# A decoder layer on eight cores: the last output-weight chunk loaded in two halves, two load orders loosened, the last head's fillers reordered

**Profiler page.** The page is one execution under the profiler, slowest core; times in us unless marked ns, Lnnn a source line. Parts: engine busy times, 40 slices in busy tenths (PEclk is TensorE's granted clock), DMA queues, the critical chain, the costliest instruction groups (busy, mean ns, idle before and its releaser), DMA issues.

```text
span 1658.7 us, 27591 instructions; the slowest of 8 cores (1647.0 to 1658.7 us)
## 1 busy us (share of the span) xinstructions
PE 1612.6 (97%) x11126; PEld 1006.3 (61%) x11126; DVE 482.2 (29%) x737; ACT 269.7 (16%) x461; POOL 95.8 (6%) x136
## 2 busy tenths in 40 slices
PE   4999999999999997999999999999999999999997
PEld 2788877455555553444444444444444478888996
DVE  0062100156556564981111111111111101120248
ACT  0211111244444431341000000000000000000000
POOL 3100000000000010000010010000000000001000
PEclk9999999999999998999999999999999999999999
DMA  9999654236544798555467485444444254444553
GB/s 147 152 176 178 121 101 76 46 57 87 78 70 70 144 166 181 171 150 106 76 99 124 77 128 95 77 76 77 77 76 77 50 203 71 71 71 72 82 135 153
DMA packets 138614, 175.90 MB, mean 106 GB/s; under 512 B 54483, under 2 KB 85715, under 8 KB 136956
## 3 DMA queue, kind: packets, MB, share of 16 engines
q0 software_dynamic: 63168, 114.30, 43.9%
q1 hardware_dynamic: 75324, 59.85, 14.0%
HBM read 265.31 MB, written 23.11 MB: 174 GB/s over the span
## 4 chain that ended last, share of the span: by engine, by line
PE 93%; DMA 6%; DVE 1%; POOL 0%; issue 0%; ACT 0%; DVEq 0%; POOLq 0%; ACTq 0%
PE psf L338 66%; PE psf L1131 19%; DMA ring<-winv 3%; DMA woc<-wout 2%; PE psf L386 2%; DMA xTo<-xTo 1%; PE psf L852 1%; PE psf L679 1%; PE psf L680 1%; PE psf L703 0%; PE psf L706 0%; PE psf L705 0%; PE psf L704 0%; PE psf L1013 0%; PE psf L810 0%
## 5 line engine op out<-in xcount | busy, mean ns | idle before, releaser
L338 PE MATMUL psf<-x1T,gu 128*128 128x512 bf16 x2816 | 608.4, 379 | 0.4 <-ACT sgt L1040 0.4
L338 PEld LDWEIGHTS psf<-x1T,gu 128*128 128x128 bf16 x2816 | 275.3, 98 | 332.1 <-issue 0.8
L1043 DVE TENSOR_TENSOR hTa<-psf,sgt 128x512 bf16<-128x512 f32 x64 | 44.3, 692 | 386.7 <-PE psf L338 376.5
L338 PE MATMUL psf<-xTo,ring 128*128 128x512 bf16 x640 | 153.6, 379 | 0.0
L1040 ACT ACTIVATE sgt<-psf 128x512 f32<-128x512 f32 x88 | 52.5, 597 | 532.8 <-PE psf L338 530.9
L338 PE MATMUL psf<-xTh,ring 128*128 128x512 bf16 x512 | 127.1, 379 | 0.0
L1131 PE MATMUL psf<-wdB,hTa 128*128 128x256 bf16 x1024 | 117.0, 273 | 0.0
L338 PE MATMUL psf<-ring,xTh 128*128 128x256 bf16 x1024 | 112.3, 273 | 0.0
L338 PEld LDWEIGHTS psf<-ring,xTh 128*128 128x128 bf16 x1024 | 100.2, 98 | 11.8
L1131 PEld LDWEIGHTS psf<-wdB,hTa 128*128 128x128 bf16 x1024 | 99.9, 98 | 11.4
L338 PE MATMUL psf<-woc,ocatT 128*128 128x512 bf16 x384 | 87.1, 387 | 9.3 <-DMA woc<-wout 9.3
(11 more groups left out here) (153 smaller groups left out, 1389.5 us busy)
## 6 DMA issues: line engine op xcount, KB each, us to landing
gu<-wgu POOLq DMA_DIRECT2D x44, 1024.0 KB, 9.0
wdB<-wd POOLq DMA_DIRECT2D x16, 704.0 KB, 14.6
wdA<-wd POOLq DMA_DIRECT2D x12, 704.0 KB, 14.8
xTh<-xTh POOLq DMA_DIRECT2D x8, 1024.0 KB, 50.9
ring<-winqk POOLq DMA_DIRECT2D x8, 1024.0 KB, 11.5
woc<-wout POOLq DMA_DIRECT2D x8, 1024.0 KB, 18.6
Y<-x1d SPq DMA_DIRECT2D x8, 1024.0 KB, 15.3
vd<-vst SPq DMA_DIRECT2D x96, 64.0 KB, 8.4
```

The source lines that it names most:

```text
L338: return [(lambda e, ps, k=k: e.matmul(ps, lhsT=lhs(k), rhs=rhs(k), start=(k == 0), stop=(k == n - 1))) for k in range(n)]
L1043: S.op("dve", lambda e: e.tensor_tensor(out=hT_ap(f_, slice(tb * 512, (tb + 1) * 512)), in0=ps, in1=sgt[tb][:, :], op=ALU.mult), reads=[bn ...
```

**Old kernel.**

- time, median of 3: 1662.28 us (1659.66 to 1663.72)
- profiled execution, its own time: 1660.4 us
- its span on the slowest core (core 3): 1658.7 us
- spans of the 8 cores: 1647.0 (core 7) to 1658.7 us (core 3)
- TensorE matmul (PE) busy: 1612.6 us, 97%
- VectorE (DVE), ScalarE (ACT), GpSimd (POOL) busy: 29%, 16%, 6%
- chain that ended last: PE 93%, DMA 6% (of it `woc<-wout` 2%)

**Task.**

```python
hcat = x @ w_in[l]                                    # (2, 4096, 4608)
q_d, k_d, v_d, u_sg, v_sg, q_m = jnp.split(hcat, cuts, axis=-1)
o_dil = dilated_mixture_attn(heads(q_d), heads(k_d), heads(v_d), rel_bias)
o_sg  = spatial_gating(gelu(u_sg), gelu(v_sg), sg_ln_g[l], sg_ln_b[l], w_spatial[l], b_spatial[l])
o_mem = memory_cross_attn(q_m, mem, w_mem_kv[l])
mix = jnp.concatenate([o_dil, o_sg, o_mem], axis=-1) @ w_out[l]   # 2048 x 2048
x = layer_norm(DEEPNORM_ALPHA * x + mix, ln1_g[l], ln1_b[l])
f = (silu(x @ w_gate[l]) * (x @ w_up[l])) @ w_down[l]
x = layer_norm(DEEPNORM_ALPHA * x + f, ln2_g[l], ln2_b[l])
```

**Patch.** The first half of chunk 3 (in the buffer of `ring0`) is issued at the start of head 6, the second (`ring1`) at the start of head 7; before, both were issued at the start of head 7. Chunk 1 no longer waits for `xc0`. Chunk 2 waits for the last head's `Vt4` and `T4`, no longer for `Vt16` and `T16h`; the second half of chunk 3 waits for none of them, but stands behind chunk 2 in the queue. The fillers of tiles 0 and 1 run as 14, 14, 1 and 1 products.

```diff
+        class Parts(Stream):
+            def __init__(self, parts):
+                self.parts, self.i, self.done = parts, 0, 0
+            def emit(self, n):
+                while n > 0 and self.i < len(self.parts):
+                    g, k = self.parts[self.i]
+                    m = min(n, k - self.done)
+                    run_mms(g, m)
+                    n -= m
+                    self.done += m
+                    if self.done == k:
+                        self.i, self.done = self.i + 1, 0
...
+        def load_wo_half(i, after=()):
+            S.dma("pool", cast_dma(woc[3][:, 8 * i:8 * i + 8, :],
+                                   d_wout.ap()[3].rearrange("p (k c) -> p k c", c=512)[:, 8 * i:8 * i + 8, :]),
+                  f"s_wo3{i}", after=after, writes=[f"wo3{i}"])
...
-                 (3, ["xTh1"], ["wo1"], lambda: load_wo(1, ["xc0_0"])), (4, ["xTh0"], ["wo2"], None),
-                 (8, ["ring0", "ring1"], ["wo3"], None)]
+                 (3, ["xTh1"], ["wo1"], lambda: load_wo(1)), (4, ["xTh0"], ["wo2"], None),
+                 (8, ["ring1"], ["wo31"], None)]
...
+            if h == 6:
+                S.alias(["ring0"], ["wo30"])
+                load_wo_half(0)
...
-                stream = Stream([wo0_group(t) for t in range(8)])
+                ws = [wo0_group(t) for t in range(8)]
+                stream = Parts([(ws[0], 14), (ws[1], 14), (ws[0], 1), (ws[1], 1)] + [(g, 15) for g in ws[2:]])
...
-                    for c in (2, 3):
-                        load_wo(c, ["Vt4", "T4", "Vt16", "T16h"])
+                    load_wo(2, ["Vt4", "T4"])
+                    load_wo_half(1)
...
-                             OCA + [f"wo{c}"], evac)
+                             OCA + ([f"wo{c}"] if c < 3 else ["wo30", "wo31"]), evac)
```

More of the change, by code:

```diff
@@ L335, in left @@
                 return sum(len(g.mms) - g.pos for g in self.groups[self.i:])
+        class Parts(Stream):
[10 more added lines that the diff above has]
+                        self.i, self.done = self.i + 1, 0
+            def left(self):
+                return sum(k for _, k in self.parts[self.i:]) - self.done
         def acc_mms(lhs, rhs, n=16):
@@ L1091, in build_program @@
         load_gu(5)
-        S.alias(["wo3", "xr0", "xr1", "xr0b", "xr1b", "ln_b", "xb0", "xb1"], ["wd0", "wd1"])
+        S.alias(["wo30", "wo31", "xr0", "xr1", "xr0b", "xr1b", "ln_b", "xb0", "xb1"], ["wd0", "wd1"])
         S.alias(OCX, Yn(0))
```

**After the run.** The kernel needs nearly the same time, 0.29% more.

The kernel after took 1667.55 us (median of 8) against 1660.88 us before (median of 8): ratio 1.0029, 95% interval 1.0018 to 1.0040, so 0.3% slower where 0.8% faster was forecast. The profiled execution took 1667.6 us and spans 1658.2 to 1666.1 us on its cores (before 1647.0 to 1658.7). All rows of after are of its slowest core, core 0; those of before are of core 3.

The account below looks back on a forecast made before the run. It took TensorE as the limit until tile 0's output projection, then its wait for chunk 3. Removing 9.3 us of waiting and 2.6 us of lower clock, about 12 us, it took 1662.3 less 12 to 14: 1649 us, range 1645.5 to 1654.

Parts of the forecast that it names:

- the late wait: Output projection of token tile 0: TensorE's 9.3 us standstill until chunk 3 lands, on the slowest core, would go.
- 2.6 us of lower clock: The 15 early products behind the chunk 3 gap lost about 2.6 us to a lower clock; this would go too.
- The step that chunk 2 leaves near 590: Head 7: chunk 2 and chunk 3's second half leave once Vt4 and T4 are there, near 590, landing near 620.
- The danger that was named: Head 7: earlier weights crowd value loads, TensorE stalls some 10 us, chunk 3 still comes late; about 1670 us.
- the whole slower side: Whole kernel: slower by over 0.3%, given a chance of 0.03.
- the floor of the cores: All cores: the fastest waits only 1.6 us for chunk 3 and spans 1647.0; without the wait all reach about 1646.
- the interleaved fillers: Tile 0 fillers: the new order brings nothing; the piece waiting 2.1 us for oc6 is emitted at the same place.

**Why the prediction was wrong.**

**The main cause.** The forecast was about 12 us faster, 1649 us. Loading half of chunk 3 at the start of head 6 took the late wait for that chunk away, as forecast. But letting chunk 1 go without waiting for xc0, behind that half and chunk 0, held back Vt16 of head 6: three loads on SyncE's queue, 768 KB together, the values that the last units of head 6 read. TensorE stood still for them for 11.2 us in the middle of head 6 on the slowest core (3.3 to 12.9 us by core). Both parts are needed for that stall, and a third part of the change, the loosened wait of chunk 2, makes a stall of its own where chunk 1 is not early:

| first half of chunk 3 | chunk 1 | chunk 2 | time, ratio to before (95%) | where TensorE waits for loads between 540 and 665, slowest core |
|---|---|---|---|---|
| late, fillers as before | after xc0 | after all values | 1 (kernel before) | chunk 3: 9.3 us |
| early | early | loosened | 1.0029 (1.0018 to 1.0040), kernel after | Vt16 of head 6: 11.2 us |
| late | early | loosened | 0.9956 (0.9939 to 0.9973) | values of head 7: 3.2 and 1.5 us |
| early | after xc0 | loosened | 1.0007 (0.9995 to 1.0018) | Vt16 of head 7: 11.6 us |
| early, but behind Vt16 of head 6 | early | loosened | 0.9994 (0.9983 to 1.0006) | head 7: first values 8.5 us, chunk 0 1.6 us |
| early | early | after all values | 1.0020 (1.0009 to 1.0031) | Vt16 of head 6: 11.7 us |
| early | after xc0 | after all values | 0.9953 (0.9940 to 0.9967) | chunk weights: 4.3 us |
| early, fillers as before | after xc0 | after all values | 0.9932 (0.9908 to 0.9956) | Vt16 of head 6: 0.5 us |

**The term of the sum that was left out.** The prediction took 9.3 us of waiting and 2.6 us of lower clock off the path and charged nothing for the loads that the earlier weights would delay. That delay cost about as much as the gain. In the kernel before, Vt16 of head 6 was issued at 552.05, 3.7 us ahead of the first weights, and all of it was there 7.2 us later. Its reader wants it 29.4 us after its first issue. With only the half moved forward, so that it was in flight ahead of Vt16 with chunk 0 behind, it took 29.8 us, and TensorE waited 0.5 us. With chunk 1 as well it took 40.5 us, 11.1 us too long, and TensorE waited 11.2 us. Much of that was lost in the issue: the third piece left 16.6 us after the first, at 568.92.

**The step that chunk 2 leaves near 590.** The prediction let chunk 2 leave when Vt4 of head 7 is there, near 590, and chunk 3 land near 620. Chunk 2 left at 604.77, 2.7 us earlier than before. Vt4 stood in SyncE's queue behind Vt16 of head 6, whose issue took 24.4 us instead of 3.5: Vt4 was issued at 596.45 instead of 579.12. The second half of chunk 3 landed at 635.6. It was in time all the same, because TensorE came to the early products 15.4 us later (641.67 against 626.27).

**The account,** slowest core against slowest core. Head 7's first scores start at 602.83 us instead of 589.01, 13.8 us later: 11.2 us of waiting, and most of the rest the products behind it at a lower clock. The granted clock on the slowest core of the kernel after (stretch, length, busy time of TensorE, its weight loads, VectorE, ScalarE and GpSimd, granted clock, DMA share, GB/s):

```profile
582.00:593.00 11.00, 0.05 (x1) 0.08 (x2) 0.00 (x0) 0.30 (x1) 0.00 (x0) 0.73 1.03 192
593.00:598.00 5.00, 5.00 (x26) 2.54 (x27) 2.32 (x4) 0.45 (x1) 0.00 (x0) 0.56 0.95 294
598.00:603.00 5.00, 4.68 (x48) 2.73 (x47) 3.87 (x7) 1.70 (x4) 0.00 (x0) 1.00 0.94 178
```

While TensorE stood idle the granted clock fell to a mean of 0.73, and behind the gap it was 0.56, near the lower of its two levels (1.2 of 2.4 GHz); from 598 it was 1.00 again. Five products behind the gap took 2.34 us, five before it 1.24 us. From head 7 to the early products of the chunks another 1.6 us were lost, and from there the missing late wait gave back 12.0 us: the first product of head 7's own rows starts at 651.38 us instead of 647.99, 3.4 us later. Another 4.0 us on this core came at the end, behind a wait of 2.2 us for the down projection's weights; three of eight cores waited there (0.5 to 2.2 us), and its cause is open.

**The danger that was named, and its chance.** The prediction did name the crowding of value loads, but in head 7 only, and gave the whole slower side 3%. What should have raised that chance stood in the page before: in the three slices from 539 to 664 us the DMA engines were busy to 7, 9 and 8 tenths; a view of 560 to 580 alone has a share of 1.04. The price stood in the trace of before too: Vt16 of head 7, issued at 588.97 with chunk 1 in flight, took 13.49 us to issue, where that of head 6 took 3.52. Moving 3 MB of weights (half of chunk 3, and chunk 1) forward into a stretch that is nearly full was bound to delay something there; which load misses its time is to be looked for by what each load's reader allows.

**What was right.** The late wait, its price and the floor of the cores. With the half alone early, the wait of 9.3 us for chunk 3 was gone (at most 0.8 us of waiting for chunk weights was left on any core). The time was 1652.61 and 1654.15 us, 0.7% below the kernel before, and the fastest core spanned 1645.2 us, where 1646 was expected; the others came to up to 1652.5, so the floor was not common to all. The 2.6 us of lower clock were read rightly: behind the late wait, from 642 to 648 us, the granted clock was 0.55. Also right: the interleaved fillers do not remove the 2.1 us wait for head 6's output. It stands in every kernel, because the first piece emitted behind the norm is products 11 to 14 of tile 0 in either order, and every piece of a group but its first asks for that output.

**What to carry to other kernels.**

An earlier load is paid for by the loads that share the DMA engines with it. Before a wait in front of a load is loosened, list for each small load behind it when it is issued, when its last piece lands now, and when its reader wants it. Here 7.2 us of 29.4 us were used; 1 MB of weights just ahead of it, with 2 MB behind, made that 29.8, and 2 MB more behind it 40.5. Go by the last piece and not by the largest: the reader waits for all. Take the parts of such a change one by one; here one part alone gained 0.7%, and the two loosened waits beside it took all of it back.

**What the hardware showed that was not expected.**

A load on SyncE's queue is slowed already while it is issued. Three pieces of Vt16 (768 KB together) took 24.4 us to issue instead of 3.5 when weights were in flight, and loads behind them in that queue slipped with them: xc0 left 17.5 us later and Vt4 of head 7 17.3 us later, though TensorE was within 0.5 us of the kernel before until 581.73.

The two queues do not share by bytes. From 563 to 577 us of the kernel after both had work, and the DMA view of that stretch shows:

```profile
q0 software_dynamic: 1061, 2.11, 91.7%
q1 hardware_dynamic: 1058, 0.27, 14.4%
```

GpSimd's queue moved 1061 packets of about 2 KB, SyncE's 1058 packets of about 250 bytes: as many packets, and an eighth of the bytes. By that count, as an estimate, each MB of weights in flight lets some 128 KB of values through, which fits that 2 MB more behind Vt16 delayed it further. The Trainium skill, page "DMA: Bandwidth & Descriptors", section "Queues, rings and completion order", says that each engine goes round between the queues that have work for it and changes only at the end of a packet. The trace agrees in kind: equal counts are what turns of one packet each would give, and the queue with the small packets got far fewer bytes, so its loads waited.
